# A gated FFN loop whose iteration splits one weight pair of the next one ahead of its gated products, scan products ahead of the scan step, and short matmuls ahead of more pairs

### What is the reference?

```python
h = rmsnorm(x, g_pre_mix) * (1 + scale_m) + shift_m          # shifts, scales, gates: silu(c) @ w_ada + b_ada
z = h @ w_in                                                 # 2048 columns to ten parts
y_a = mla_branch(q_lat, kv_lat, k_rope, ...) @ w_branch_a    # 8 heads of attention from latents of rank 512 and 256
y_b = gla_branch(gq, gk, gv, g_lr, g_og, ...) @ w_branch_b   # gated linear attention, 4 heads, a cumulative decay
merged = sigmoid(gate_a) * y_a + sigmoid(gate_b) * y_b
x = x + gate_m * rmsnorm(merged @ w_mix_out, g_post_mix)

h = rmsnorm(x, g_pre_ffn) * (1 + scale_f) + shift_f
u = h @ w_ffn_up                                             # 2048 -> 2 x 5632
acc = conv_b + sum(shifted(u, 2 - i) * conv_w[i] for i in range(3))   # causal, over tokens
a, val = split(acc)
f = (gelu(a) * val) @ w_ffn_down                             # 5632 -> 2048
x = x + gate_f * rmsnorm(f, g_post_ffn)
```

### Which lines change?

In the FFN loop, the splits of the next iteration's units 4 and 5 (the last pair of part 0) move from that iteration's start to the end of this one, ahead of the gated products `hidden`; the first iteration's come ahead of the loop, and the places of the `w_ada` units shift. In the scan, VectorE makes the products of a level ahead of the scan step for the next, and ScalarE its decays, and the root for the latents, ahead of the tile copies of the same pair. Short matmuls (`pace`) are put ahead of pairs 2, 12, 22 and 32, of the first tile group `og` in its first two passes, and of the passes of `ga`.

```diff
--- before.py
+++ after.py
@@ -529,12 +529,15 @@
                         if j == 1:
                             ins.then_inc(tile_ready, 1)
 
-            def feature_pair(u, t0, kt0, first, last, moving, slot, seed=None, moving_ready=None, bank0=None, paced=False):
+            def feature_pair(u, t0, kt0, first, last, moving, slot, seed=None, moving_ready=None, bank0=None, paced=False,
+                             side=None):
 
                 pe.wait_ge(lo_done, u + 2)
                 if moving_ready is not None:
                     pe.wait_ge(moving_ready, (kt0 // 4 + 1) * (2 if moving is ht else 1))
                 bank0 = t0 % BANKS if bank0 is None else bank0
+                if side is not None:
+                    pace(moving, side)
                 for b in range(2):
                     if first:
                         tile_free(t0 + b, None if seed is None else seed + b)
@@ -805,7 +808,8 @@
                     feature_pair(u, t0, kt0, first, last, ot if kind == "ba" else og_s, slot, None,
                                  og_lo if kind == "bb" else None, None, True)
                 else:
-                    feature_pair(u, t0, kt0, first, last, ht, slot, SEEDS[i], h_lo, None, kind == "gb")
+                    side = 7 if k == 2 else 5 if k in (12, 22, 32) or kind == "og" and k < LAT and g == 0 else None
+                    feature_pair(u, t0, kt0, first, last, ht, slot, SEEDS[i], h_lo, None, kind in ("ga", "gb"), side)
 
                 if k == 1:
                     pe.wait_ge(rows_loaded, 9 * 16)
@@ -909,7 +913,7 @@
                     return
                 loaded = total[u] if g is None else total[u] + g * (16 * per // RING)
                 free = ((pairs_used, p0 + (j - 2) // 2 + 1) if j < nu else (tile_ready, t0 + nt) if j < nu + 2
-                        else (pairs_used, p0 + nu // 2))
+                        else (pairs_used, p0 + nu // 2 + (j - nu - 2) // 2))
                 split(u, u % RING, loaded, *free)
 
             def two_tiles(bank):
@@ -1088,8 +1092,12 @@
                           accum_out=stat[:, 8 + 4 * t + g:9 + 4 * t + g]).then_inc(tile_half, 1)
                 else:
                     split_pair(k + 2)
+                    if k == LAT + 1:
+                        lat_root()
                     if k == GLA:
                         gate_log()
+                    if 2 <= k - GLA <= LEVELS - 1:
+                        decays(k - GLA)
                     if last and kind not in ("ba", "bb"):
                         if (kind, g) == ("ga", 0):
                             act.wait_ge(qk_ready, LEVELS - 1)
@@ -1110,7 +1118,6 @@
                     lat_square()
                     nc.scalar.preload_act_table(ACT.Sqrt)
                 if k == LAT + 1:
-                    lat_root()
                     lat_split(0)
                 if k == LAT + 2:
                     lat_split(1)
@@ -1123,8 +1130,6 @@
                     exps(h)
                 if k == MLA + 10:
                     gate_exp()
-                if 2 <= k - GLA <= LEVELS - 1:
-                    decays(k - GLA)
                 n = k - OUT
                 if 1 <= n <= 8:
                     gla_copy(n - 1)
@@ -1175,7 +1180,7 @@
                 A(h2t[:, 2 * b:2 * b + 4, 0], h2_f[:, 2 * b:2 * b + 4], ACT.Copy).then_inc(h2_hi, 1)
 
             u0, (t0, p0), a0 = 2 * FFN, START[PAIRS[FFN][0]], 5 * ADA_BLOCK
-            for j in (2, 3):
+            for j in range(2, 6):
                 split_at(u0, j, t0, p0)
 
             def ffn_group(g, with_ada):
@@ -1212,17 +1217,33 @@
                     nc.scalar.dma_start(ada[:, 3], w_ada[bass.ds((2 * g + n // 2) * P, P), bass.ds(5 * D + n % 2 * AC, AC)])\
                         .then_inc(ada_loaded[3], 16)
 
-                for part in range(2):
-                    for j in range(4, 10):
-                        split_ffn(part, j)
-                        if with_ada and j in (4, 8):
-                            load_ada(2 * part + j // 8)
-                    for n in range(4):
-                        tap(part, n)
-                    for j in (10, 11):
-                        split_ffn(part, j)
-                    for b in range(2):
-                        gelu(b) if part == 0 else hidden_hi(b)
+                if with_ada:
+                    load_ada(0)
+                for j in range(6, 10):
+                    split_ffn(0, j)
+                if with_ada:
+                    load_ada(1)
+                for n in range(4):
+                    tap(0, n)
+                for j in (10, 11):
+                    split_ffn(0, j)
+                for b in range(2):
+                    gelu(b)
+                for j in (4, 5):
+                    split_ffn(1, j)
+                if with_ada:
+                    load_ada(2)
+                for j in range(6, 10):
+                    split_ffn(1, j)
+                if with_ada:
+                    load_ada(3)
+                for n in range(4):
+                    tap(1, n)
+
+                for j in range(10, 14):
+                    split_ffn(1, j)
+                for b in range(2):
+                    hidden_hi(b)
 
             with act.Fori(0, 8) as g:
                 ffn_group(g, True)
@@ -1233,7 +1254,7 @@
             for g in range(2):
                 for n in range(2):
                     first, tg, pg = u0 + 44 * g + 22 * n, t0 + 4 * g + 2 * n, p0 + 20 * g + 10 * n
-                    for j in range(2 if g or n else 4, 22):
+                    for j in range(2 if g or n else 6, 22):
                         split_at(first, j, tg, pg, 22, 2)
                     for t in range(NT):
                         m, bank = 2 * n + t, (t0 + 2 * n + t) % BANKS
@@ -1582,9 +1603,9 @@
                 if 1 <= k - GLA - 1 < LEVELS:
                     select(k - GLA - 1)
                 if 2 <= k - GLA < LEVELS:
+                    products(k - GLA)
                     if k - GLA < LEVELS - 1:
                         scan(k - GLA)
-                    products(k - GLA)
                 if 12 <= k - OUT < 24:
                     gla_norm(k - OUT - 12)
                 if k == ROWS:
@@ -1711,24 +1732,33 @@
                     V.tensor_tensor(hid[:, kts, 1], hid_f[:, b], hid[:, kts, 0].bitcast(F32), ALU.subtract)\
                         .then_inc(hid_lo, 1)
 
-                for part in range(2):
-                    for j in range(4, 10):
+                def ffn_splits(part, js):
+                    for j in js:
                         split_at(u0 + 8 * part, j, g, 16)
-                        if with_ada and j == 7:
-                            late_ada(2 * part)
-                    taps(part, 0)
-                    for j in (10, 11):
-                        split_at(u0 + 8 * part, j, g, 16)
-                    taps(part, 1)
-                    if with_ada and part == 0:
-                        late_ada(1)
-                    if part:
-                        for b in range(2):
-                            hidden(b)
-                        if with_ada:
-                            late_ada(3)
-                        for b in range(2):
-                            hidden_lo(b)
+
+                ffn_splits(0, (6, 7))
+                if with_ada:
+                    late_ada(0)
+                ffn_splits(0, (8, 9))
+                taps(0, 0)
+                ffn_splits(0, (10, 11))
+                if with_ada:
+                    late_ada(1)
+                taps(0, 1)
+                ffn_splits(1, range(4, 8))
+                if with_ada:
+                    late_ada(2)
+                ffn_splits(1, (8, 9))
+                taps(1, 0)
+                ffn_splits(1, (10, 11))
+                if with_ada:
+                    late_ada(3)
+                taps(1, 1)
+                ffn_splits(1, (12, 13))
+                for b in range(2):
+                    hidden(b)
+                for b in range(2):
+                    hidden_lo(b)
             with dve.Fori(0, 8) as g:
                 ffn_group(g, True)
             with dve.Fori(8, FF // UC) as g:
@@ -1738,9 +1768,9 @@
             for g in range(2):
                 for n in range(2):
                     first = u0 + 44 * g + 22 * n
-                    for j in range(2 if g or n else 4, 22):
+                    for j in range(2 if g or n else 6, 22):
                         split_at(first, j)
-                        if g == 0 and n == 0 and j == 5:
+                        if g == 0 and n == 0 and j == 7:
                             dve.wait_ge(post_f_loaded, 16)
                             gate_gain(1, gg_f, gpost_f)
                     for t in range(NT):
```

### What does the profiler show before the change?

How to read it: one execution, slowest core, us unless ns; L and a number is a source line. 1 busy time by engine, 2 the same in 40 slices (tenths; PEclk the granted TensorE clock), 3 DMA queues, 4 the chain that set the end, 5 groups by cost and what they waited for, 6 DMA issues and landing times.

```text
span 1669.1 us, 29167 instructions
## 1 busy us (share of the span) xinstructions
PE 1590.7 (95%) x11610; PEld 1492.9 (89%) x11610; DVE 1133.4 (68%) x1309; ACT 815.3 (49%) x1052; POOL 7.3 (0%) x11
## 2 busy tenths in 40 slices
PE   1999999999999999999996999999999999999997
PEld 1999999879999999999885999999999999788886
DVE  5778767887767798876555677777777666544444
ACT  4557776655444634443444554544454454343342
POOL 0000000001000000000000000000000000000000
PEclk8999999999999999999998999999999999999999
DMA  8999978875348979876654577777776656555553
GB/s 296 319 330 325 317 263 243 290 246 163 112 152 301 336 266 316 290 275 235 227 185 144 177 232 235 237 234 235 234 226 226 192 185 206 180 194 193 185 198 128
DMA packets 196861, 389.31 MB, mean 233 GB/s; under 512 B 18455, under 2 KB 31513, under 8 KB 196009
## 3 DMA queue, kind: packets, MB, share of 16 engines
q1 hardware_dynamic: 192171, 371.39, 66.6%
q10 hardware_dynamic: 4608, 16.78, 3.1%
HBM read 386.02 MB, written 2.10 MB: 233 GB/s over the span
## 4 chain that ended last, share of the span: by engine, by line
PE 81%; DVE 9%; issue 4%; ACT 4%; DMA 2%; DVEq 0%; SPq 0%; ACTq 0%
PE ps L552 17%; PE ps L554 17%; PE ps L556 17%; PE ps L579 8%; PE ps L580 8%; PE ps L581 8%; DVE w_lo L1264 3%; DMA ada<-in_w_ada 2%; ACT w_hi L897 2%; PE ps L737 2%; DVE conv_v L1692 1%; DVE acc L1298 1%; DVE acc L1287 1%; PE ps L676 0%; DVE hid_f L1705 0%
## 5 line engine op out<-in xcount | busy, mean ns | idle before, releaser
L1264 DVE TENSOR_TENSOR w_lo<-raw,w_hi 128x1024 fp32r<-128x1024 f32 x530 | 626.3, 1222 | 474.8 <-ACT w_hi L897 474.2
L897 ACT ACTIVATE w_hi<-raw 128x1024 fp32r<-128x1024 f32 x530 | 534.2, 1053 | 691.8 <-PE ps L556 457.4
L552 PE MATMUL ps<-h2t,w_hi 128*128 128x256 f32 x1408 | 393.0, 279 | 2.7 <-DVE w_lo L1264 2.7
L554 PE MATMUL ps<-h2t,w_hi 128*128 128x256 f32 x1408 | 391.1, 278 | 0.0
L556 PE MATMUL ps<-h2t,w_lo 128*128 128x256 f32 x1408 | 391.1, 278 | 0.0
L552 PE MATMUL ps<-ht,w_hi 128*128 128x256 f32 x1136 | 321.9, 283 | 0.7 <-DVE w_lo L1264 0.7
L556 PE MATMUL ps<-ht,w_lo 128*128 128x256 f32 x1136 | 318.1, 280 | 0.0
L554 PE MATMUL ps<-ht,w_hi 128*128 128x256 f32 x1136 | 318.1, 280 | 0.0
L552 PEld LDWEIGHTS ps<-h2t,w_hi 128*128 128x128 f32 x1408 | 266.0, 189 | 4.3 <-DVE w_lo L1264 4.3
L556 PEld LDWEIGHTS ps<-h2t,w_lo 128*128 128x128 f32 x1408 | 264.7, 188 | 0.0
L554 PEld LDWEIGHTS ps<-h2t,w_hi 128*128 128x128 f32 x1408 | 264.4, 188 | 0.0
(11 more groups left out here) (266 smaller groups left out, 1974.4 us busy)
## 6 DMA issues: line engine op xcount, KB each, us to landing
raw<-in_w_ffn_up SPq DMA_DIRECT2D x176, 512.0 KB, 4.5
raw<-in_w_in SPq DMA_DIRECT2D x168, 512.0 KB, 5.2
ada<-in_w_ada SPq DMA_DIRECT2D x160, 512.0 KB, 6.5
raw<-in_w_ffn_down SPq DMA_DIRECT2D x88, 512.0 KB, 3.9
raw<-in_w_branch_b SPq DMA_DIRECT2D x32, 512.0 KB, 5.1
raw<-in_w_mix_out SPq DMA_DIRECT2D x32, 512.0 KB, 4.4
ada<-in_w_ada ACTq DMA_DIRECT2D x32, 512.0 KB, 3.9
raw<-in_w_branch_a SPq DMA_DIRECT2D x16, 512.0 KB, 5.7
```

The source lines that it names most:

```text
L552: mm(o, w_hi[:, s, k, cols], moving[:, kt, 0], start=opens, stop=False, skip_group_check=True)
L554: mm(o, w_hi[:, s, k, cols], moving[:, kt, 1], start=False, stop=False, skip_group_check=True)
L897: A(w_hi[:, slot], raw[:, slot], ACT.Copy).then_inc(hi_done, 1)
L1264: V.tensor_tensor(w_lo[:, slot], raw[:, slot], w_hi[:, slot].bitcast(F32), ALU.subtract)\
```

### How fast was the old version?

| what | value |
|---|---|
| median of three runs | 1667.85 us (1663.76 to 1673.78) |
| the profiled execution's own time | 1670.86 us |
| its span in the trace | 1669.1 us |
| TensorE matmul busy | 1590.7 us, 95% of the span, 11610 matmuls |
| VectorE busy | 1133.4 us, 68% |
| ScalarE busy | 815.3 us, 49% |
| mean granted TensorE clock | 0.984 |
| DMA | 389.31 MB, mean 233 GB/s |
| chain that ended last | TensorE 81%, VectorE 9%, issue 4%, ScalarE 4%, DMA 2% |

### What happened to the run time?

The kernel now needs 1.3% less time.

The changed kernel took 1645.38 us (median of four runs, 1643.21 to 1646.19) against 1665.8 us of the kernel before in the same comparison. The ratio is 0.9867, with a 95% interval of 0.9831 to 0.9903: between 16 and 28 us less.

The account below looks back on a forecast made before the run. TensorE was taken to bound the kernel, busy for 95% of the span. FFN with seam minus 11 us, scan minus 3.5, latent root and other waits minus 1, short matmuls minus 1: 16.5 off 1667.85, 1651 us, 8 in 10 between 1643 and 1660.

Parts of the forecast that it names:

- That only TensorE's waits and pitch count: Whole kernel: with TensorE busy for 95% of the span, only its waits and the pitch of its matmuls can shorten it.
- The FFN's stops: First eight FFN iterations: TensorE stops once each, ahead of part 0's last pair, near 0.5 us; removing them saves 4 us.
- The pitch behind the stops: FFN: after five of eight stops matmuls run 4.4% sparser, 1.2 us an iteration; with a similar later stretch about 7 us.
- The seam to the down projection: From the FFN loop into the down projection: minus 1 us.
- The scan: Scan levels: products delay TensorE by 3.9 us in all; with the scan step behind the products, minus 3.5 us.
- The latent root: Latent stage: an earlier root, together with other waits on low halves, gives minus 1 us.
- The short matmuls of the first passes: Feature pairs before 180 us: 2 us gained, about 3 paid for 14 short matmuls, 2 back in sigmoid gate passes: minus 1.
- The way to the other side: FFN: VectorE late for part 1's first pair, all eleven iterations stop and run sparse, 1677 us; slower by over 0.5%: 0.04.

### Why was the prediction right, and where its sizes were off?

Forecast were 1651 us, in a range of 1643 to 1660 us, and faster by over 0.5% with a chance of 0.86. Measured were 1645.38 us, a ratio of 0.9867. The direction held, and so did the two largest mechanisms, the stops in the FFN and the late products in the scan; the sum was 16.5 us where the medians differ by 20.4 us.

**The main cause** is that TensorE, the engine that bounds the kernel, no longer stops once in each of eight FFN iterations. With the FFN part alone put into the kernel before, it took 1654.66 us against 1665.67 (ratio 0.9935), 11.0 of some 21 us. With everything of the change but these splits put behind the gated products again, the ratio was 0.9927 instead of 0.9867, and the FFN loop took 496.28 us instead of 483.25, of which the eight stops make 10.2 us. The second cause is the order of products and scan step on VectorE: with this swap alone the kernel took 1664.15 us against 1670.85 (ratio 0.9962). All changes of order outside the FFN, put in alone, gave 8.7 us, the added short matmuls alone 1.3 us. The three parts add up: 11.0 + 8.7 + 1.3 = 21.0 us.

**That only TensorE's waits and pitch count** (the pitch is the time from one matmul's start to the next) held in part. The gain came with no less work on VectorE, which is busy for 1133.4 us before and 1134.8 us after. But a third thing counts too, the granted clock, as the scan shows below.

**The FFN's stops** were put at eight times 0.5 us, from an idle time of 0.34 us. The low halves are now ready 1.8 us ahead of need, where 1.5 had been estimated. A stop was a little dearer than forecast: the starts lie 0.5 us further apart at the stop, and the pair behind it takes 0.1 us more, so that a dense iteration with a stop takes 44.28 us against 43.66, and eight stops make 5.0 us. They lie in the second to the ninth iteration, not in the first eight.

**The pitch behind the stops** was put at 7 us. That a stop can leave TensorE at a sparser pitch held; the size was one trace's luck. After a stop TensorE goes on either at 113 ns a matmul (dense) or at 118 ns (sparse), and it keeps the sparse pitch until a short matmul. In the four traces with the old loop and no short matmul behind the stop, 5, 1, 0 and 7 of the eight stops were followed by it, at 1.05 us each. The loop of the same code took 494.67, 491.52, 490.09 and 497.43 us, against 483.26 and 483.25 us without stops in two traces. So the loop's gain is 6.8 to 14.2 us from trace to trace, and a prediction from one trace should have given this term a range. The expectation that a short matmul with no stop behind it keeps the pitch dense came true in both traces of the loop without stops, but it is not assured: the loop's first iteration, which opens with a short matmul in every kernel, was sparse from its start in four of eight traces, 1.7 us longer. The stops and the pitch together, 4 and 7 us, were entered in the sum as 10 us and not as 11.

**The seam to the down projection** was put at 1 us and was 1.4 us (12.37 to 10.99 us).

**The scan** was put at 3.5 us from its waits of 3.9 us, and this was the term most in error: the six pairs became 7.9 us shorter (63.21 to 55.27 us). What was left out is the clock. Behind a stop of 1.86 us the granted clock went to 1.2 GHz for 6.8 us. Matmuls of 256 columns start every 213 ns there and not every 118 ns, from which about 3 us of those 6.8 are lost, an estimate. About 1 us is left. It fits a stop costing more than its idle time, as in the FFN, but no run splits it off. With the products ahead of the scan step there is neither stop nor half clock. The clock row had been on the page; the term needed the stretch behind the wait, not the wait alone.

**The latent root** was put, with the other waits on low halves, at 1 us. The changes of order with it shortened its stage by 0.8 us, the swap without it by 0.1 us.

**The short matmuls of the first passes** were put at 1 us net. Alone they gave 1.3 us, with an interval that holds zero; in the traces pairs 2 to 23 went from 125.7 us, as most kernels without them have it, to 124.10. Three sizes were off against each other. The 2 us expected back in the sigmoid gate passes did not come (pairs 63 to 76 took 93.33 us before and 93.37 after). A pair opened by a short matmul is 0.1 us longer (5.55 for 5.44 us), not 0.2. And the traces have 9 more short matmuls than the kernel before, not 14: pair 22 is of another kind and gets none.

**The way to the other side**, VectorE late for part 1's first pair, did not come: those low halves are ready 1.4 us ahead. With the two splits behind the gated products it was the last pair of part 0 that TensorE stopped for, by 1.15 us, twice as long as in the kernel before. The price of 1677 us did not follow from its own terms: eleven iterations at 0.5 and 1.2 us each are 18.7 us on top of the forecast, 1670 us.

Two smaller differences between the profiled executions are not tied to any part by these runs. A half clock stretch near 232 us is in four of the eight traces, with and without the parts of the change, and one near 780 us is missing in two only, the full change and its variant with the splits behind. They cost about 1.5 and 1.6 us, and in the kernel before the pairs behind the second also ran at the sparse pitch, 0.7 us more. Whether the second is chance or comes of the parts together stays open.

The Trainium skill (TensorE: Matmul & The Clock Gate, section "Back-to-back issue gap") says that in a real stream of weight loads and matmuls both set the spacing; no run here separates the two. It gives 262 cycles for an isolated matmul of 256 columns, which would be an estimate of 109 ns at 2.4 GHz. The traces measure 113 and 118 ns at a granted clock of 1.00, so the measured pitches decide here.

### What carries over to other kernels?

When the bounding engine stops for a short time at a fixed place of a loop, find what the producing engine does just ahead of the late product and ask whether that work has its own deadline further off; here the gated products could wait, and the split for the next pair could not. Price such a stop with what stands behind it, the granted clock and the pitch of the next windows, and not with the idle time alone: 3.9 us of waits in the scan were worth 7.9 us. Where a state behind a stop comes by chance, compare it over several traces of the same code before it goes into a sum.

### What did the runs show of the hardware?

- The same stream of weight loads and matmuls of 256 columns ran at two pitches, 113 and 118 ns, at a granted clock of 1.00 in both. The choice falls at a stop or at other short work, and differs from run to run of the same code.
- A short matmul of 64 columns in the middle of the stream ended the sparse pitch each time: all 21 sparse spells of the FFN loops that met one ended there. One right behind a stop did not always prevent it (the spell from 1115 us in the kernel with a short matmul behind each stop), nor did the one that opens the FFN loop: its first iteration was sparse from the start in four of eight traces.
- In the first passes, pairs 12 to 19, behind a group of one-column matmuls, were sparse in all five traces without the added short matmuls and dense in all three with them.
- Matmuls of 512 columns show two pitches too: 229 ns as a rule, and 233 ns in pairs 20, 21, 117 and 118 of the kernel before, which follow sparse feature pairs.
- A stop of 1.86 or 1.87 us of TensorE in the scan, with 32 matmuls of 64 columns behind it, was followed by 6.8 to 10.2 us at 1.2 GHz in four of four traces. Without the stop, the same small matmuls had no such stretch in four of four. The FFN's stops, of 0.34 us idle and in one kernel 0.99 us, were never followed by a half clock stretch.
